# A decoder step with gathered experts: picks that lag by engine, sample queries between blocks of an output projection, weights in 8 KB runs, a ring of 8

### Which function is being tuned?

```python
xp = xp + merge_groups(ya, yb, yc, yd, out_g, w_out)             # four mixers, then w_out
xp = xp + cross_attend(rmsnorm(xp, g1), ca_wq, ca_wo, mk, mv)    # 4 heads, 256 memory tokens
xp = xp + peer_ffn(rmsnorm(xp, g2), peer_wq, peer_keys, peer_u, peer_v)

def peer_ffn(xt):                                                # 8 heads, 16 experts per head and row
    q = (xt @ wq).reshape(n, 8, 2, 128)
    s = einsum('phcd,hcnd->phcn', q, keys)                       # 2 x 128 key scores
    top_s, top_i = top_k(s, 16)
    cand = top_s[:, :, 0, :, None] + top_s[:, :, 1, None, :]     # 256 candidates
    best_s, best_j = top_k(cand, 16)                             # -> expert index, one of 16384
    act = gelu(einsum('pd,phkd->phk', xt, u_tab[e_idx]))
    return einsum('phk,phkd->pd', softmax(best_s) * act, v_tab[e_idx])
```

### What was edited?

Eight edits in one. (1) BLOCKS puts the sample blocks of peer_wq and the prompt blocks of ca_wo in turn: two sample blocks, one of ca_wo, three times; then the last two sample blocks and the last of ca_wo. Numbers 36 to 47 are renamed by that. (2) The addition of a ca_wo block's first unit to X1 is held back until the next turned sample result has been copied. (3) The statistic of the prompt's norm is a stage of its own (stat_p); for the first norm it stands ahead of the sample's norm. (4) Picks lag: at the place of a pick, DVE handles pick p, ACT p-1, PE p-2. By the end of the last "score" PE has done 17 picks (20 before). (5) One ring of 8 slots throughout; RB is gone. (6) Each weight block lies in memory as 8 KB per partition, so a load is 128 runs of 8 KB. The host arranges this before the launch. (7) SP loads X1 right behind dve_gn and before block 22, the mk_s tiles before block 23, and block 31 between the fourth and fifth mv_s tile; MK and MV follow mv_s; scross_k stands ahead of all prompt queries of ca_wq. (8) The top-k of iteration 3 moves from the units into the picks of iteration 1.

```diff
-    + [("peer_wq", 256 * h, 256, "S") for h in (0, 2, 4, 6, 1, 3, 5, 7)]
-    + [("ca_wo", 256 * i, 256, "TP") for i in range(4)]
+    + [x for i, (g, h) in enumerate(((0, 2), (4, 6), (1, 3), (5, 7)))
+       for x in (("peer_wq", 256 * g, 256, "S"), ("peer_wq", 256 * h, 256, "S"), ("ca_wo", 256 * i, 256, "TP"))]
...
+WQS, PQS, WOP = (24, 25, 26, 27), (36, 37, 39, 40, 42, 43, 45, 46), (38, 41, 44, 47)
-NSLOT, EARLY = 13, 8
+NSLOT = 8
+LAG_ACT, LAG_PE = 1, 2
...
-           ("part", 0), ("unit", (WOUT + 3, 2)), ("norm_s", 0)]
-        + [("small", b) for b in range(WQS, WQS + 4)] + [("turned", WQS + 3), ("norm_p", 0), ("lin", WQP), ("scross_k", None)]
+           ("part", 0), ("unit", (WOUT + 3, 2)), ("stat_p", 0), ("norm_s", 0)]
...
+           ("turned", WQS[3]), ("norm_p", 0), ("scross_k", None)]
+        + [("lin", b) for b in range(WQP, WQP + 4)] + [("scross_v", None), ("cross", (0, 2))]
...
+        + [("cross", (2, 5)), ("part", 1), ("cross", (5, 8)), ("norm_s", 1), ("cross", (8, 11))]
+        + [x for i in range(3) for x in
+           (("small", (PQS[2 * i], None)), ("small", (PQS[2 * i + 1], PQS[2 * i])), ("unit", (WOP[i], 0)),
+            ("turned", PQS[2 * i + 1]), ("unit", (WOP[i], 1)))]
+        + [("small", (PQS[6], None)), ("small", (PQS[7], PQS[6])), ("turned", PQS[7]), ("score_s", None)]
+        + [("topk", (0, 0, 9)), ("unit", (WOP[3], 0)), ("topk", (0, 9, 14)), ("gate", 0), ("unit", (WOP[3], 1)),
+           ("stat_p", 1), ("grow", 0), ("norm_p", 1)]
+        + [("topk", (1, 0, 7)), ("unit", (PQP, 0)), ("topk", (1, 7, 14)), ("pick", 1), ("unit", (PQP, 1))]
+        + [x for b in range(PQP + 1, PQP + 4) for i in range(2) for x in (("pick", 1), ("unit", (b, i)))]
+        + [("pick", 1), ("score", 0), ("pick", 2)]
...
-            sp.dma_start(W[:, b % RING, :, 0:n], io[name].rearrange("(k p) n -> p k n", p=P)[:, :, c0:c0 + n])\
+            sp.dma_start(W[:, b % RING, 0:KC * n], io[name][:, KC * c0:KC * (c0 + n)])\
...
-        for b in range(20, 23):
+        for b in range(20, 22):
             load_block(b)
         sp.wait_ge(*at("dve_gn", 3))
+        for t, (t0, m) in enumerate(TILES):
+            sp.dma_start(X1[0:m, t, :], io["x_all"][t0:t0 + m, :]).then_inc(S.sem("X1_in"), 16)
+        load_block(22)
         for j in range(2):
             sp.wait_ge(S.sem(f"out_stage{j}"), 16 * 8)
-        for t, (t0, m) in enumerate(TILES):
-            sp.dma_start(X1[0:m, t, :], io["x_all"][t0:t0 + m, :]).then_inc(S.sem("X1_in"), 16)
...
-        load_block(23)
+        sp.wait_ge(S.sem("out_sp"), 16 * (n_out + 5))
         for b in (0, 2, 4, 6, 1, 3, 5, 7):
             sp.dma_start(MR[:, b, :], io["mk_s"][b]).then_inc(S.sem(f"mr{b}_in"), 16)
-        for b in range(24, 31):
+        for b in range(23, 31):
             load_block(b)
+        for b in (0, 2, 4, 6, 1, 3, 5, 7):
+            if b == 1:
+                load_block(31)
+            sp.wait_ge(*at("pe_mr", ("k", b)))
+            sp.dma_start(MR[:, b, :], io["mv_s"][b]).then_inc(S.sem(f"mr{b}_in"), 16)
...
-        picked = [0]
+        picked, due = [0], [-LAG_PE]
         def pick(count):
-            for p in range(picked[0], picked[0] + count):
+            due[0] += count
+            for p in range(picked[0], max(due[0], 0)):
...
+            if b in WOP[0:3] and i == 0:
+                held.append(b)
+                return
+            add(b, i)
...
-            if b == WOUT:
+            if b == WOUT and i:
                 dve.wait_ge(S.sem("X1_in"), 16 * 3)
...
-            if EARLY <= p < 32:
-                pool.wait_ge(S.sem("pe_free"), p - EARLY + 1)
-            elif 32 <= p < 37:
-                pool.wait_ge(S.sem("pe_s"), 9)
-            elif p >= 37:
+            if p >= NSLOT:
                 pool.wait_ge(S.sem("pe_free"), p - NSLOT + 1)
```

More of the change, by code:

```diff
@@ L695, in _, with weights @@
         turn(0, 3)
+        def weights(b, k):
+            n = BLOCKS[b][2]
+            return W[:, b % RING, k * n:(k + 1) * n]
         def product(u, k):
@@ L779, in small @@
                 product(unit_of(b, 0), k)
[L780 to L781 removed]
+            if before is not None:
+                turned(before)
         def gap(label, n=GAP):
```

114 lines of the change are left out of this document (50 added, 64 removed).

### Where does the old version spend its time?

One profiled execution on the slowest core, in us unless ns is written; L12 is line 12 of the kernel. 1 busy time (PEld: TensorE's weight loads), 2 busy tenths in 40 slices (PEclk: granted clock), 3 DMA queues, 4 the chain that ended last, 5 costly groups with the idle time before them and its releaser, 6 DMA issues.

```text
span 1359.7 us, 17521 instructions
## 1 busy us (share of the span) xinstructions
PE 873.3 (64%) x6516; PEld 498.0 (37%) x6516; DVE 669.3 (49%) x1709; ACT 362.7 (27%) x1004; POOL 378.5 (28%) x366
## 2 busy tenths in 40 slices
PE   6998898977778688677854445544455444544443
PEld 5787766654556466455621101110011000110000
DVE  2363224554020134513546767666666766676554
ACT  3232112342021131221133333232233323333222
POOL 0500032700000001111154444354444444444430
PEclk9999997997879887889975555555555555555555
DMA  8431125730696656965679999999999999999995
GB/s 295 125 94 32 63 90 177 246 97 23 259 373 261 214 164 223 376 230 203 223 312 421 421 421 421 421 421 422 420 422 420 422 420 422 421 421 421 421 422 234
DMA packets 114291, 404.23 MB, mean 297 GB/s; under 512 B 8832, under 2 KB 71488, under 8 KB 74784
## 3 DMA queue, kind: packets, MB, share of 16 engines
q0 software_dynamic: 43520, 306.24, 55.1%
q1 hardware_dynamic: 68384, 94.79, 20.3%
q10 hardware_dynamic: 2304, 2.10, 0.4%
HBM read 397.67 MB, written 5.42 MB: 296 GB/s over the span
## 4 chain that ended last, share of the span: by engine, by line
DMA 45%; PE 38%; DVE 6%; ACT 5%; issue 4%; POOL 2%; SPq 0%; ACTq 0%; DVEq 0%; POOLq 0%
DMA RA<-peer_uv,idx 38%; PE ps L712 12%; PE ps L732 7%; PE ps L1318 3%; DMA W<-ca_wq 2%; DMA RB<-peer_uv,idx 2%; DVE RA L2285 2%; PE ps L868 1%; PE ps L1296 1%; ACT dg L1702 1%; POOL RB L2384 1%; PE ps L717 1%; POOL RA L2384 1%; ACT gl L1696 1%; PE ps L1188 1%
## 5 line engine op out<-in xcount | busy, mean ns | idle before, releaser
L1318 PE MATMUL ps<-RA,dg 128*32 128x256 f32 x1504 | 189.8, 595 | 253.5 <-ACT dg L1702 253.5
L2384 POOL DMA_INDIRECT RA<-peer_uv,idx x188 | 201.5, 1072 | 538.0 <-PE ps L1318 334.2
L2285 DVE CUSTOM_DVE_ANT_0 RA<-RA,gr 128x1024 f32<-128x1024 f32 x129 | 157.3, 1225 | 125.6 <-DMA RA<-peer_uv,idx 125.6
L1318 PE MATMUL ps<-RB,dg 128*32 128x256 f32 x800 | 106.4, 628 | 131.1 <-ACT dg L1702 131.1
L1318 PEld LDWEIGHTS ps<-RA,dg 128*32 128x32 f32 x1504 | 43.3, 136 | 397.8 <-issue 397.3
L712 PE MATMUL ps<-xT,W 128*128 128x256 f32 (+1 forms) x672 | 172.0, 414 | 10.1 <-DMA W<-ca_wq 8.4
L1696 ACT ACTIVATE gl<-act 128x1 f32<-128x1 f32 x288 | 58.0, 201 | 427.6 <-DVE act L2285 427.4
L712 PEld LDWEIGHTS ps<-xT,W 128*128 128x128 f32 x672 | 132.5, 201 | 44.8 <-DMA W<-ca_wq 8.8
L2384 POOL DMA_INDIRECT RB<-peer_uv,idx x100 | 110.5, 1105 | 130.5 <-PE ps L1318 120.5
L1318 PEld LDWEIGHTS ps<-RB,dg 128*32 128x32 f32 x800 | 24.2, 141 | 215.4 <-issue 215.4
L2285 DVE CUSTOM_DVE_ANT_0 RB<-RB,gr 128x1024 f32<-128x1024 f32 x63 | 77.2, 1225 | 51.2 <-DMA RB<-peer_uv,idx 51.2
(11 more groups left out here) (415 smaller groups left out, 1189.0 us busy)
## 6 DMA issues: line engine op xcount, KB each, us to landing
W<-peer_wq SPq DMA_DIRECT2D x16, 1024.0 KB, 7.2
W<-w_in SPq DMA_DIRECT2D x11, 1024.0 KB, 5.5
MR<-mk_s SPq DMA_DIRECT2D x8, 1024.0 KB, 15.1
W<-ca_wq SPq DMA_DIRECT2D x8, 1024.0 KB, 8.3
MR<-mv_s SPq DMA_DIRECT2D x8, 1024.0 KB, 11.2
W<-ca_wo SPq DMA_DIRECT2D x8, 1024.0 KB, 7.4
W<-ca_wk SPq DMA_DIRECT2D x4, 1024.0 KB, 5.7
W<-ca_wv SPq DMA_DIRECT2D x4, 1024.0 KB, 5.6
```

The lines of the kernel that those rows point to most:

```text
L1318: ins = mm(acc(c, q), dg[:, p % 4, :], slot(p, 1)[:, 256 * q:256 * q + 256], start=False, stop=False, skip_group_check=True)
L2285: V.tensor_tensor_reduce(out=slot(p, 0), in0=slot(p, 0), in1=xrep(c), scale=1.0, scalar=0.0, op0=ALU.mult, op1=ALU.add, accum_out=act_k[:, ...
L2384: G.indirect_dma_start(both(p), None, io["peer_uv"], bass.IndirectOffsetOnAxis(ap=idx3[:, n % 3, k:k + 1], axis=0))\
```

### What were the times without the change?

| | |
|---|---|
| median of 3 runs | 1359.45 us |
| the profiled execution | 1361.64 us |
| its span, first to last instruction | 1359.7 us |
| granted TensorE clock, mean of the span | 0.705 |
| PE busy | 873.3 us, 64% |
| DVE busy | 669.3 us, 49% |
| POOL, ACT busy | 378.5, 362.7 us |
| gathers (queue q0) | 306.24 MB |
| loads and stores (queue q1) | 94.79 MB |
| chain that ended last | DMA 45%, PE 38%, DVE 6%, ACT 5% |

### Faster or slower?

The edit saved 3.0% of the run time.

| | before | after |
|---|---|---|
| median | 1358.49 us (4 runs, 1356.64 to 1363.72) | 1318.46 us (4 runs, 1316.85 to 1321.42) |
| profiled execution, its span | 1361.64, 1359.7 us | 1317.24, 1315.4 us |
| PE busy | 873.3 us | 853.9 us |
| loads on queue q1, share of the span | 20.3% | 19.2% |

The ratio is 0.9702, 95% interval 0.9668 to 0.9736: faster by 3.0%. The prediction was 1322, in a range from 1306 to 1343.

A forecast was written before the change was run, and what follows sets the result against it. Transfers alone pace the last 640 us; the end depends on the first gather and when the stream runs freely, at PE's residuals. Terms -11.4 + 17.2 - 50.4 + 7.5 = -37.1; 1361.6 - 37.1 - 2.2 = 1322 us, range 1306 to 1343.

The forecast's parts named there:

- The picks' lag: First gather to residuals: PE's wait in 16 picks between units goes, 18.2 us; rival, lag frees nothing, 1340, chance 0.10.
- The ring of 8 costs nothing: Free stream: a round of 19.9 us leaves 16.4 for landing; rival, the ring starves, 1417, chance 0.04.
- Part 4: The stream from the residuals on: 25 gathers issued by then, not 28, so 7.5 us more to fetch.
- The share of 0.63: DMA share between 570 and 690 us, before the free stream, read as transfers waiting for PE.
- block 23 waited: Product with w_out; the rival said block 23 does not wait: 10.3 us better, 1312, chance 0.15.
- the transfers did not bind: Ahead of the stream; the rival said transfers bind already, so only the later first gather counts: 1365, chance 0.03.
- Sample rows loaded earlier: Product with w_out: 10.6 us gained at X1's copy, 10.3 lost waiting for block 23 and restarting; net -0.3.
- Prompt statistic ahead of the sample's norm: Sample queries and prompt's norm: queries start 4.5 us later, waits of 3.09 and 2.0 go; net -0.6.
- Block 31: Prompt's queries: issued between mv_s loads, PE's wait of 8.38 us goes and two units behind it quicken; -10.0.
- 8 KB runs: Weight loads: 1.05 MB takes 2.5 instead of 3.0 us, so block 35, awaited by PE, gains 0.5.
- The groups: Before first gather: three groups of two sample blocks and one ca_wo block, 11 + 26 = 37 us.
- First gather to the residuals: That stretch: ca_wo blocks moved out 21.8, gate waits 8.7, waits between units 18.2, three picks 1.7; -50.4 us.

The follow-up runs named there:

- the last experiment: Three more picks between the last units of the prompt's queries, against the kernel with ca_wo behind the scores again (1287.6): 1280.83 us, ratio 0.9443.

### Why was the prediction right, and where its terms were off?

**Right, as argued.** The sum of the terms was -37.1 us, the spans differ by 44.3, the medians by 40.0. That it came so near is in part luck: the rows of the table are off by 25 us if their sizes are added and by 7.2 with their signs, because the waits that came cost more than predicted and the stretches where waits went won more. *The picks' lag* frees what it was said to free: pitch 4.22, and 5.3 when it is undone. *The ring of 8 costs nothing*: landings of 16.4 were predicted at about 16.4, and the rest of a round is 3.5 or 3.6 at all four sizes. *Part 4*, the stream from the residuals on, came out at +7.6 for +7.5. *The share of 0.63* did mean that transfers waited for PE: the residuals came 51.9 us earlier, and the span is shorter by that, less the 7.6 for three gathers more. The residuals, at 634.50, fall just outside the 635 to 648 that the prediction named, the first gather inside its 540 to 547. Of the rivals, none came about: block 23 waited, the lag paid, the transfers did not bind, the ring did not starve; with four slots it does. The low end of the range is not the sum that the prediction gives for it: 1322 with block 23 on time is 1312, and half of the groups' predicted waits (2.0 in each of two) is 2, so 1310 and not 1306. Nothing measured hangs on that.

**Terms that were mis-sized**, in the order of the sum:

- *Sample rows loaded earlier*, -0.3: measured +2.7. The wait for block 23 was there, 11.40 instead of 7.6, since more bytes stood in the queue with it than were counted; the restart was 1.9 and not 2.7.
- *Prompt statistic ahead of the sample's norm*, -0.6: measured -3.8. The waits were priced right, PE's idle time is 8.0 us before and 7.9 after; what was missing is the clock. In the kernel before the granted clock was 0.50 from 392 to 404 us, through one short wait after another; with the change the waiting is one piece of 6.16 us, and the clock is 0.98 from 403 on:

```profile
392.00:398.00 6.00, 4.80 (x68) 3.47 (x60) 0.58 (x4) 0.56 (x2) 0.00 (x0) 0.50 1.09 353
398.00:404.00 6.00, 3.01 (x36) 2.46 (x36) 1.94 (x6) 2.72 (x7) 0.00 (x0) 0.50 1.03 340
```

```profile
397.00:403.00 6.00, 5.32 (x74) 4.32 (x74) 0.12 (x2) 0.94 (x3) 0.00 (x0) 0.50 0.26 55
403.00:409.00 6.00, 4.85 (x86) 4.20 (x86) 1.03 (x8) 1.60 (x5) 0.00 (x0) 0.98 1.00 363
```

  But the one long wait does not always bring the clock back so soon. With the 1 KB rows PE waits the same 6.16 us, and the clock was still 0.50 behind it:

```profile
402.00:408.00 6.00, 5.53 (x60) 4.60 (x50) 0.87 (x6) 0.90 (x3) 0.00 (x0) 0.50 1.04 348
```

  Of the twelve profiled executions with the long wait, eight take 18.2 to 18.7 us for this stretch and four 19.8 to 21.1; the two with short waits take 22.1 and 21.6. So between 0.5 and 4 us are shown, and this edit does not decide how much of it comes.

- *Block 31* and *8 KB runs*, -10.5: measured -14.1. Block 31's part is there: PE multiplies by all of ca_wq without a stop (below), where it waited 8.38, and 1.8 of half speed went with the wait. The first two units behind the norm, at half speed before, are 2.4 shorter, and a wait of 0.69 is gone; block 35's own product takes 1.07 and not 1.93. The 0.5 for block 35's load did not show: PE waits 3.75 for it and waited 3.56, the load takes 5.4 and took 5.18. In the new order the runs do help it, since with 1 KB rows the wait is 4.92 and the load takes 6.5; why the new order costs the load about as much stays open. PE's timeline before, and after:

```profile
408.51 9.39 PE L712 MATMUL ps<-xT,W 128*128 128x256 f32 x32 [0.69 <-ACT xT L1606]
...
475.18 1.93 PE L722 MATMUL ps<-W,YT 128*32 128x256 f32 x16 [3.56 <-DMA W<-ca_wo]
```

```profile
416.20 27.89 PE L712 MATMUL ps<-xT,W 128*128 128x256 f32 x128
...
463.37 1.07 PE L722 MATMUL ps<-W,YT 128*32 128x256 f32 x16 [3.75 <-DMA W<-ca_wo]
```

- *The groups*, 37 us in all: measured 41.0. The two waits were 2.75 and 2.87 for 2.0 each, and the half-speed units behind them, 5.41 and 6.57, had not been priced. The other parts of that stretch came out within 1 us of their terms. Together with the rows above it, this puts the first gather 7.7 us later instead of 5.8.
- *First gather to the residuals*, -50.4: measured -59.6. Waits were 26.9 of the prediction (8.7 and 18.2), and PE's idle time fell by 26.7; the work taken out was 23.5, and its busy time fell by 32.9. So the whole error is products that ran faster than counted, since the kernel before had run at half speed there behind its waits. 5.1 of it are three units that took 5.15 to 5.74 instead of 3.72, and 1.7 is the copying of the tokens, 1.98 instead of 3.70 (which may be chance, see the last section). The stretch (columns as in the earlier trace rows) and PE's timeline in it, before and then after:

```profile
537.51:686.44 148.93, 112.89 (x817) 84.25 (x815) 62.47 (x177) 33.53 (x86) 27.14 (x28) 0.91 0.72 259
...
573.48 3.70 PE L1296 MATMUL ps<-XN,const 32*32 32x512 f32 x32 [0.78 <-ACT xT L1606]
...
582.99 5.74 PE L712 MATMUL ps<-xT,W 128*128 128x256 f32 x16
...
608.08 5.15 PE L712 MATMUL ps<-xT,W 128*128 128x256 f32 x16
...
637.59 5.41 PE L712 MATMUL ps<-xT,W 128*128 128x256 f32 x16
```

```profile
545.16:634.50 89.34, 80.02 (x696) 60.87 (x696) 53.87 (x155) 30.78 (x81) 25.68 (x25) 0.98 0.94 361
...
554.72 1.98 PE L1296 MATMUL ps<-XN,const 32*32 32x512 f32 x32 [0.79 <-ACT xT L1609]
```

All but the first have mainly one cause: a wait was priced at its length, and the clock that PE loses with it was priced only at X1, block 23 and block 31. Where waits went, the change gained more than predicted; where they came, less.

### What carries over to other kernels?

A load that is moved forward on a queue delays all behind it by its bytes: add up everything that is not yet landed when the late one is issued, also what left just before. A wait on PE mostly has a second price, the units behind it at half speed, here up to 2.9 us for a wait of 2.9; several short waits in a row can cost more than a single long one, here 0.5 to 4 us. And where transfers wait for PE ahead of a free stream, count what is left to fetch when the stream starts: each pick brought forward cost PE 0.57 and saved about 2.5 (the three of the last experiment 1.8 each).
